# Cosines moved to VectorE, dt's first steps ahead of a convolution, later waits in the down projection: an 8-core hybrid encoder block

**Trace summary.** How to read it: one execution, slowest core, us unless ns; L and a number is a source line. 1 busy time by engine, 2 the same in 40 slices (tenths; PEclk the granted TensorE clock), 3 DMA queues, 4 the chain that set the end, 5 groups by cost and what they waited for, 6 DMA issues and landing times.

```text
span 371.4 us, 7113 instructions; the slowest of 8 cores (369.7 to 371.4 us)
## 1 busy us (share of the span) xinstructions
PE 359.6 (97%) x2305; PEld 311.3 (84%) x2305; DVE 256.4 (69%) x456; ACT 191.5 (52%) x325; POOL 50.9 (14%) x59
## 2 busy tenths in 40 slices
PE   7899999989999999999999999999999999999995
PEld 5798978868888788887888899999888788889983
DVE  1789794978867757496757743237657888878775
ACT  2356552154344634394436272527667666666653
POOL 1000016500036222022202020303100000000000
PEclk9999999998999999999999999999999999999999
DMA  6999994101000110101010699999898999999001
GB/s 153 286 334 344 330 324 154 40 19 56 30 29 2 58 57 2 57 2 56 12 47 2 208 301 340 336 366 314 267 308 300 278 340 317 343 334 331 27 1 56
DMA packets 18451, 66.49 MB, mean 179 GB/s; under 512 B 2224, under 2 KB 2608, under 8 KB 18032
## 3 DMA queue, kind: packets, MB, share of 16 engines
q1 hardware_dynamic: 18416, 66.05, 54.4%
HBM read 65.31 MB, written 0.52 MB: 177 GB/s over the span
## 4 chain that ended last, share of the span: by engine, by line
PE 76%; DVE 7%; ACT 7%; issue 6%; DMA 2%; DVEq 0%; SPq 0%; ACTq 0%; POOLq 0%
PE ps_proj L1353 26%; PE ps_proj L1182 23%; PE ps_proj L1460 7%; PE ps_attn L1486 5%; ACT w_hi L427 3%; PE ps_turn L1378 3%; DMA x_first<-x 2%; DVE w_lo L748 2%; PE ps_turn L1364 2%; PE ps_attn L1402 1%; PE ps_proj L1272 1%; PE ps_turn L1310 1%; DVE conv L923 1%; PE ps_proj L1295 1%; PE ps_attn L1404 1%
## 5 line engine op out<-in xcount | busy, mean ns | idle before, releaser
L1353 PE MATMUL ps_proj<-hT,w_hi 128*128 128x512 f32 x320 | 80.9, 405 | 0.0
L748 DVE TENSOR_TENSOR w_lo<-raw,w_hi 128x1024 fp32r<-128x1024 f32 x54 | 66.4, 1229 | 7.6 <-ACT w_hi L427 4.8
L1353 PEld LDWEIGHTS ps_proj<-hT,w_hi 128*128 128x128 f32 x320 | 59.8, 192 | 13.9 <-issue 0.6
L427 ACT ACTIVATE w_hi<-raw 128x1024 fp32r<-128x1024 f32 x54 | 56.4, 1045 | 2.9 <-DMA raw<-w 2.8
L923 DVE SCALAR_TENSOR_TENSOR conv<-pre,vec_sb,conv 128x1024 f32<-128x1024 f32 x30 | 42.5, 1418 | 4.0 <-ACT conv L489 1.9
L1182 PEld LDWEIGHTS ps_proj<-h,raw 128*128 128x128 f32 x352 | 42.6, 190 | 1.9 <-issue 0.2
L1182 PE MATMUL ps_proj<-h,raw 128*128 128x130 f32 x352 | 43.1, 275 | 0.0
L1353 PE MATMUL ps_proj<-hT,w_lo 128*128 128x512 f32 x160 | 40.7, 396 | 0.0
L1353 PEld LDWEIGHTS ps_proj<-hT,w_lo 128*128 128x128 f32 x160 | 30.1, 188 | 7.3
L1182 PE MATMUL ps_proj<-x_sb,raw 128*128 128x136 f32 (+2 forms) x224 | 33.4, 308 | 1.8 <-DMA raw<-w 1.2
L1182 PEld LDWEIGHTS ps_proj<-x_sb,raw 128*128 128x128 f32 x224 | 30.8, 190 | 4.7 <-issue 3.0
(11 more groups left out here) (229 smaller groups left out, 554.8 us busy)
## 6 DMA issues: line engine op xcount, KB each, us to landing
raw<-w SPq DMA_DIRECT2D x114, 512.0 KB, 8.3
x_sb<-x SPq DMA_DIRECT2D x3, 1024.0 KB, 16.2
x_first<-x SPq DMA_DIRECT2D x2, 512.0 KB, 7.5
x_own<-x_ext SPq DMA_DIRECT2D x1, 520.0 KB, 5.9
out<-o SPq DMA_DIRECT2D x2, 256.0 KB, 2.1
cst_sb<-cst SPq DMA_DIRECT2D x1, 395.0 KB, 13.0
vec_sb<-vec SPq DMA_DIRECT2D x1, 145.0 KB, 9.6
qswap<-qraw SPq DMA_DIRECT2D x4, 34.0 KB
```

What stands on the lines that cost most here:

```text
L427: nc.scalar.activation(w_hi[buf(n)][:, :], raw[slot(SPLIT[n])][:, :], ACT.Copy).then_inc(w_hi_done, 1)
L748: nc.vector.tensor_tensor(w_lo[buf(n)][:, :], raw[slot(SPLIT[n])][:, :], w_hi[buf(n)][:, :].bitcast(F32), ALU.subtract).then_inc(w_lo_done, 1)
L1353: ins = mm(pa[:, n, :], weights[wt][:, k * P:(k + 1) * P], hT[:, k, part_, n * 512:(n + 1) * 512], start=k == 0 and wt == "hi" and part_ = ...
```

**Old kernel.**

| what | value |
|---|---|
| time, median of 3 runs | 375.39 us (375.24 to 408.06) |
| profiled execution | 373.92 us |
| its span, slowest of 8 cores | 371.4 us (369.7 to 371.4) |
| busy share of the span: PE, DVE, ACT, POOL | 97%, 69%, 52%, 14% |
| chain that ended last, by engine | PE 76%, DVE 7%, ACT 7%, issue 6%, DMA 2% |
| waits of PE for `dA`, in total | 1.8 us, once |
| waits of PE in down columns for `w_lo` | 1.5 us, twice |

**Reference program.**

```python
h = rmsnorm(x, norm_mix)                                        # x: 1 x 1024 x 1024, f32
z, xbc, dt_raw, q, k, v = jnp.split(h @ w_in, splits, axis=-1)
xbc = silu(causal_dwconv(xbc, conv_w, conv_b))                  # 4 taps; xs (16 heads of 64), B, C (2 groups of 128)
dt = softplus(dt_raw + dt_bias); a = -exp(a_log)
y = ssd_chunked(xs, dt, a, B, C) + d_skip * xs                  # scan over decays exp(cumsum(dt * a))
ssm_out = rmsnorm(y * silu(z), ssm_norm)
q = partial_rope(rmsnorm(q, q_norm), positions)                 # 16 heads of 64; k: 4 heads, same
attn_out = band_attention_with_sinks(q, k, v, sinks)            # window of 128, softmax with a sink
x = x + concat([ssm_out, attn_out]) @ w_out
gate, val = jnp.split(rmsnorm(x, norm_ffn) @ w_ffn_in, 2, axis=-1)   # 2816 wide each
x = x + (silu(causal_dwconv(gate, ffn_conv_w, ffn_conv_b)) * val) @ w_ffn_out   # 3 taps
```

**Patch.** Five edits, none of which changes what is computed:

1. The transfer of the first columns of `vec` is issued by ScalarE's queue as its first instruction instead of by SP's.
2. The multiplications by the cosine (one for k, three for q) go from GpSimd to VectorE, into block 0 between the means of k and the taking of block 0's second half. GpSimd makes the four wave tiles in block 0, ahead of the `pow` of the k roots, and tells VectorE by a semaphore.
3. `decays_begin` goes ahead of `convolve(0)`; the addition of one follows it directly; ScalarE's Exp and Ln go to the end of block 0, behind `split_hi(2)`; the rest, `decays_end`, goes to the end of block 0 on VectorE, behind `split_lo(2)`.
4. The last two operations of `decays_end` become one.
5. A down column waits at its head for `w_hi` and the high part of the hidden column, ahead of its second pass for `w_lo`, and ahead of its third for the low part of the hidden column. In the last column the two products of the first pass come first, then the rest of the left half and the rest of the right half.

```diff
-            sp.dma_start(vec[:, 0:NK], vec_d[:, 0:NK]).then_inc(gain_in, 16)
...
+            act.dma_start(vec[:, 0:NK], vec_d[:, 0:NK]).then_inc(gain_in, 16)
             act.wait_ge(eps_set, 1)
...
@@ ScalarE, block loop
-                    nc.scalar.activation(ea[:, :], vec[:, VEC["a_log"]], ACT.Exp)
-                    act.wait_ge(dt_abs, 1)
-                    nc.scalar.activation(t2[:, :, :], t2[:, :, :], ACT.Exp, scale=-1.0).then_inc(dt_exp, 1)
-                    act.wait_ge(dt_one, 1)
-                    nc.scalar.activation(t4[:, :, :], t3[:, :, :], ACT.Ln).then_inc(dt_ln, 1)
...
                 if b + 2 < NB:
                     split_hi(b + 2)
+                if b == 0:
+                    nc.scalar.activation(ea[:, :], vec[:, VEC["a_log"]], ACT.Exp)
+                    act.wait_ge(dt_abs, 1)
+                    nc.scalar.activation(t2[:, :, :], t2[:, :, :], ACT.Exp, scale=-1.0).then_inc(dt_exp, 1)
+                    act.wait_ge(dt_one, 1)
+                    nc.scalar.activation(t4[:, :, :], t3[:, :, :], ACT.Ln).then_inc(dt_ln, 1)
@@ GpSimd, block loop
-                if b == 1:
-                    pool.wait_ge(waved, 1)
-                    for dst, at, gain in ((k_wave, 0, "gk"), (q_wave, NKEY - NQ, "gq")):
-                        nc.gpsimd.tensor_scalar(dst[:, 0], wave[:, 0, at:], one(gain + "_pair"), None, ALU.mult)
-                        ins = nc.gpsimd.tensor_scalar(dst[:, 1], wave[:, 1, at:], one(gain), None, ALU.mult)
-                    c.link(ins)
-                    nc.gpsimd.tensor_tensor(kT[:, :, :], kraw[:, :, :], over(k_wave[:, 1, :], 2), ALU.mult).then_inc(k_cos, 1)
-                if b == 2:
-                    for a in range(3):
-                        q_cosine(a)
...
                     nc.gpsimd.memset(qswap[:, :], 0.0).then_inc(swaps_clear, 1)
+                    pool.wait_ge(waved, 1)
+                    for dst, at, gain in ((k_wave, 0, "gk"), (q_wave, NKEY - NQ, "gq")):
+                        nc.gpsimd.tensor_scalar(dst[:, 0], wave[:, 0, at:], one(gain + "_pair"), None, ALU.mult)
+                        nc.gpsimd.tensor_scalar(dst[:, 1], wave[:, 1, at:], one(gain), None, ALU.mult).then_inc(waves_made, 1)
                     pool.wait_ge(k_ms_done, 1)
@@ VectorE
+            def cosines():
+                dve.wait_ge(waves_made, 2)
+                nc.vector.tensor_tensor(kT[:, :, :], kraw[:, :, :], over(k_wave[:, 1, :], 2), ALU.mult).then_inc(k_cos, 1)
+                dve.wait_ge(taken, NPAIR)
+                for a in range(3):
+                    nc.vector.tensor_tensor(by_block(qT[:, part_cols(a)], a), by_block(qraw[:, part_cols(a)], a), part_wave(a, 1), ALU.mult).then_inc(q_cos, 1)
...
-            def decays_end():
+            def decays_one():
                 dve.wait_ge(dt_exp, 1)
                 nc.vector.tensor_scalar(t3[:, :, :], t2[:, :, :], 1.0, None, ALU.add).then_inc(dt_one, 1)
+
+            def decays_end():
                 dve.wait_ge(dt_ln, 1)
...
-                c.link(nc.vector.tensor_tensor(dA[:, :, :], dt[:, :, :], over(ea[:, :], NT), ALU.mult))
-                nc.vector.tensor_scalar(dA[:, :, :], dA[:, :, :], -1.0, None, ALU.mult).then_inc(dA_ready, 1)
+                nc.vector.scalar_tensor_tensor(dA[:, :, :], dt[:, :, :], -1.0, over(ea[:, :], NT), ALU.mult, ALU.mult).then_inc(dA_ready, 1)
@@ VectorE, block loop
                     nc.vector.tensor_scalar(k_ms[:, :], k_sums_ps, 1.0 / HD, EPS, ALU.mult, ALU.add).then_inc(k_ms_done, 1)
+                    cosines()
                 take_half(b, 1)
                 if b in (1, 2):
                     read_b(b - 1)
-                if b == 1:
-                    decays_end()
...
+                if b == 0:
+                    decays_begin()
                 if b < 1 + NK and b not in (4, 6, 8):
                     convolve(b)
                 if b == 0:
-                    decays_begin()
+                    decays_one()
                 if b + 2 < NB:
                     split_lo(b + 2)
+                if b == 0:
+                    decays_end()
@@ TensorE, down(f)
-                n_ = SPLIT_NO["down", f]
-                pe.wait_ge(w_lo_done, n_ + 1)
-                pe.wait_ge(hid_lo, f + 1)
+                n_, last = SPLIT_NO["down", f], f == NF - 1
+                pe.wait_ge(w_hi_done, n_ + 1)
+                pe.wait_ge(hid_hi, f + 1)
                 if f == 0:
                     pe.wait_ge(xnT_done, 2)
-                last = f == NF - 1
-                parts = [(n, o_) for n in range(3) for o_ in range(2)]
-                for n, o_ in sorted(parts, key=lambda part_: part_[1]) if last else parts:
+                passes = [(n, o_) for n in range(3) for o_ in range(2)]
+                for n, o_ in passes[:2] + sorted(passes[2:], key=lambda pass_: pass_[1]) if last else passes:
+                    if o_ == 0 and n == 1:
+                        pe.wait_ge(w_lo_done, n_ + 1)
+                    if o_ == 0 and n == 2:
+                        pe.wait_ge(hid_lo, f + 1)
```

More of the change, by code:

```diff
@@ L316, in build @@
     angles, waved = sem("angles"), sem("waved")
-    swaps_clear, k_swapped, q_swapped = (sem(n) for n in ("swaps_clear", "k_swapped", "q_swapped"))
+    swaps_clear, k_swapped, q_swapped, waves_made = (sem(n) for n in ("swaps_clear", "k_swapped", "q_swapped", "waves_made"))
     k_sq, k_ss, k_ms_done, k_widened, k_rs_turned, k_cos, k_done = (
@@ L669, in add_squares @@
                     c.link(nc.gpsimd.tensor_tensor(zr[:, 0, :], zr[:, 0, :], zr[:, k, :], ALU.add))
-            def q_cosine(a):
-                pool.wait_ge(taken, NPAIR)
-                nc.gpsimd.tensor_tensor(by_block(qT[:, part_cols(a)], a), by_block(qraw[:, part_cols(a)], a), part_wave(a, 1), ALU.mult).then_inc(q_cos, 1)
             def spread_acs(j):
```

**Effect.** Faster: a run takes 1.6% less time than it did.

The changed kernel takes 370.0 us (median; 369.6 to 371.0) where the kernel before took 375.4 beside it, 5.4 us less by these medians. The ratio over all executions compared is 0.9842 (95% interval 0.9817 to 0.9866), which makes it 5.9 us less (5.0 to 6.9). The forecast was a gain of 3.45 us, at most 4.6 with every bound at its best. So the direction and the place were right, and the size was too small by 2 us or a little more. (Executions in which the cores of one die ran slower throughout are left out of every time and comparison here.) The profiled execution took 369.6 us around a span of 368.0.

What follows compares the result with a forecast made beforehand. TensorE was taken to set the time, its wait for `dA` leading. Gains of 4.18 us on a core with the clock's fall and 2.73 without gave a middle of 3.45, so 371.9 us from 375.39; range 369.8 to 374.4.

Steps and rivals of the forecast that it cites:

- all bounds at their best: Whole kernel: every term at its upper bound, 1.84 + 1.31 + 1.0 + 0.45 = 4.6 us gained.
- The steps of dt and the cosines: VectorE, blocks 0 and 1: cosines fit in idle time, `dA` is there near 73.5, some 8 us ahead of `sum_decays(0)`.
- the margin of about 1.05 us: Ahead of block 2: block 1's first half stands at 74.1, TensorE wants it at 75.15, 1.05 us to spare.
- the 0.6 us of contention allowed to the cosines: Block 0, VectorE: cosines beside GpSimd's `pow` take 0.6 us more than about 2.3, and the take is on time.
- The wait for `dA`: TensorE ahead of `sum_decays(0)`: the whole idle time goes, 1.84 us on core 3, 1.70 on core 4.
- The clock's fall: Behind the idle time ahead of `sum_decays(0)`: it goes, 1.31 us on cores having it; the middle of both kinds was taken.
- The down columns: Waits for `w_lo` at two places: 0.46 us covered at the first, 0.27 gained at the end, together 0.73 (0.27 to 1.0).
- the last column then hangs on `w_lo` and `hid_lo`, which come no earlier: End of the down columns: limits the gain from the second wait of 1.08 us to 0.27.
- `vec`: Start: moving its issue to ScalarE's queue gains 0.3 us, at most 0.45, zero if delivery alone limits TensorE's start.
- The port: Rival, block 0: `pow` or a wave holds VectorE off, 0.95 to 2.25 us lost, 372.9 to 374.2 us; chance 0.13.
- The wait did not move on to `sum_decays(1)`: Rival, TensorE: the wait only moves on to `sum_decays(1)`, leaving 0.73 + 0.3 us, 374.4 us; chance 0.07.
- slower than before: Rival, ahead of block 2: block 1's first half comes too late, slower from 4.5 us on, 376.9 at 6; chance 0.05.

Runs made afterwards that it cites:

- experiment 5: Changed kernel with five idle additions (2.55 us) on VectorE behind `decays_end`; a single execution took 371.3 us, TensorE stood 1.63 us ahead of block 2.
- experiment 6: Changed kernel with `vec` issued by SP again: 370.2 us; with a down column's second and third pass exchanged (except the last column): 369.7; with both, the last kernel: 369.4.
- experiment 3: Kernel before with only the cosines moved to VectorE: 372.9 us; with only dt's steps moved (edits to `decays_begin` and `decays_end`), cosines left on GpSimd: 374.4 us.

**Why the prediction was right or wrong.**

The measured 370.0 us lies outside the forecast band (371.2 to 372.7) and below the 370.8 that all bounds at their best would give. Only the further microsecond put on for the spread of the cores reaches it, and the prediction had left a chance of 0.02 for more than its sum. The main mechanism held, and its sizes did not.

**The steps of dt and the cosines held.** The take of block 1's first half at 73.66 (73.5 predicted), `convolve(1)` at 79.68 (79.5), the Exp done at 86.46 (86.3), `sum_decays(1)` at 89.61 (89.5), and the margin of about 1.05 us, for which experiment 5 showed 1.15. One size within was off: the 0.6 us of contention allowed to the cosines did not come; they took 2.0 us (58.09 to 60.12) instead of 2.9. That size was taken from `pow` of q at 4.06 us, but it has 17 columns, and that of k only 8, and it takes the same 4.06 in the changed kernel; so its length did not show GpSimd waiting. And of the convolution beside it, the two instructions that began ahead of `pow` took 1.72 and 1.45 us, the one within it the plain 1.28.

**The wait for `dA`.** The step was right and a little small. From the start of block 0 to `sum_decays(0)` core 3 took 35.15 us before and 33.15 after: 2.0, not 1.84. The stretch from there to block 3 has become shorter on cores without a fall too, 9.14 to 8.81 (90.81 - 82.00); the first two products behind the wait took 0.43 and now take 0.36, and `sum_decays(1)` began 0.83 us after the turn of the block and now begins 0.66 after it (core 4 before, core 3 after). I had priced neither.

**The clock's fall is the term that was mis-sized.** I took it at 1.31 us and counted half of it, because the last two cores of one profile tied, one with a fall and one without. That tie was read wrongly. Up to TensorE's last product core 0 was 1.5 us ahead of core 3; then the later of its two output transfers took 3.5 us to land and core 3's 2.1, so that core 0 needed 4.78 us from that product to the end of its span and core 3 3.29. The time is that of the slowest of eight cores, and in 59 of 60 executions that core had lost clock, in 44 of them about twice what the earlier trace rows shows or more. The mean over the executions tells it: the last core's span went from 373.7 us (60 executions before) to 368.6 (four after), 5.1 us; that of cores without a fall only from 370.3 to 367.0, 3.3 us. The difference, 1.8 us, is about what falls cost the last core beside the idle time; half of 1.31 had been counted. The middle between two kinds of cores was the wrong thing to take; the last of eight is an extreme. The other 0.3 us came from around the span (1.89 to 1.55 us); with the down columns' edit alone it is 1.51, with the other two parts alone 1.95 and 1.86. So it came with the down columns; why was not settled.

On cores without a fall, TensorE's stretches (medians of eight cores) win 2.0 us up to `sum_decays(0)`, 0.3 from there to block 3, 0.2 and 0.6 in the down columns, and lose 0.26 ahead of the first value product: 2.9 of the 3.3.

**The down columns were mis-sized.** 0.73 predicted, 1.15 by TensorE's stretches, 1.6 (0.6 to 2.7) by the times. At the first place 0.55 instead of 0.46; at the end 0.60 instead of 0.27. The step that failed is "the last column then hangs on `w_lo` and `hid_lo`, which come no earlier": the wait of 1.08 stood at the last but one column, and the last was not held up until the two covered products had been won whole. Only experiment 6, with two more, met that limit.

**`vec` was wrong.** 0.3 predicted, none measured: TensorE's work that began at 12.22 on core 3 now begins at 12.54. This is the case of my lower bound, that delivery alone limits the start. Some of the gain was given back, too: the residual sum takes the 0.24 above. And in the changed kernel the first place in the down columns takes 42.58 instead of 42.25, and seven of eight cores still wait there for `w_lo` (0.16 us on core 3), where nothing was expected. With `vec` back on SP's queue it is 42.58 again, and with dt and cosines alone 43.16 against 42.80 before: so that loss comes with dt and the cosines. The kernel of experiment 5, which has them too, shows 42.25; why was not settled.

**The rivals.** The port didn't decide: no cosine was held off. That of k came ahead of `pow`; those of q began 0.37 us behind its start and still ended ahead of it (58.69 to 60.12, within 58.32 to 60.30), at the 0.68 us that k's took. By the rule of the Trainium skill that the prediction cites, `pow` should have held them off; this case shows otherwise, for a `pow` of eight columns. VectorE was held off in experiment 3, where GpSimd kept the cosines. The wait did not move on to `sum_decays(1)`, which had three microseconds in hand, and block 1's first half was not late: slower than before would have taken 4.5 us more on VectorE.

**What to carry to other kernels.**

Where all cores must finish, price a stall at the core that ends last: the idle time, plus what falls of clock cost the last core over many executions (here 1.8 us, between the 1.31 of one fall and the 2.91 of the longest), not the mean and not one profile's two tied cores. A long single queue carries a saving on: two microseconds off one convolution came out as the better part of a wait two blocks later. Where two engines share work beside each other, look which one gets slower in the trace before and after; here giving the cosines to the engine that had idle time made them shorter (6.9 us on GpSimd in experiment 3, 2.0 on VectorE) and the convolution too (6.05 to 4.06).

**What the runs showed of the hardware.**

**A small transfer on another queue was not faster.** Start of the changed kernel, core 3:

```profile
1.07 0.41 ACTq L545 DMA_DIRECT2D vec_sb<-vec  x1
1.07 0.38 SPq L388 DMA_DIRECT2D x_first<-x  x1
...
7.82 1.14 DVE L746 TENSOR_SCALAR x_sb<-x_first,vec_sb 128x256 f32<-128x256 f32 x4 [6.13 <-DMA vec_sb<-vec]
```

The 144 packets of ScalarE's queue, which move almost nothing, were issued at 1.07 and were what VectorE waited for at 7.82, on all eight cores; ahead on SP's queue, issued at 1.06, `vec` had landed before the first half of x did (7.35). From its issue to its landing `vec` took 1.6 to 2.7 us on the eight cores before, and 5.7 to 7.0 after. VectorE's second scaling of x, which sets the start, came 0.2 us earlier (mean of the eight cores, 11.22 to 11.02), and block 0 began at much the same time. The Trainium skill (DMA: Bandwidth & Descriptors, Queues, rings and completion order) says that each DMA engine takes its queues in turn, a packet at a time, and (Issuing engines are not separate DMA queues) that issuing from several engines saves issue time only. The late landing agrees with both.

**The same idle time does not cost every core the same.** 1.7 to 2.1 us ahead of `sum_decays(0)` were followed by no fall, by one that cost 1.3 to 1.6 us, or by one of 2.9. What decides between them was not settled here.

**A fall came without a wait, too.** Of the seven profiled kernels whose clock did not fall behind a wait for `dA` or for `pre`, three have one core with a fall in block 4. Last kernel of experiment 6, TensorE of core 3:

```profile
103.89 1.84 PE L1250 MATMUL ps_attn<-cst_sb,qsq 128*128 128x2 f32 x16
105.66 0.24 PE L1254 MATMUL ps_attn<-cst_sb,qsq 128*32 128x1 f32 x8
105.83 5.55 PE L1354 MATMUL ps_proj<-hT,w_hi 128*128 128x512 f32 x16
```

No idle time is recorded there; two microseconds of products one or two columns wide, the sums of q's squares, stand ahead, and the sixteen products behind them take 5.55 us instead of 4.01 (the changed kernel, core 3). It cost 1.53 us, and each of the three cores ended last in its execution. The other cores passed the same products at full clock. The change leaves this fall, which I had not priced; whether another order of these products would end it was not tried.
